# A decoder layer: banded attention moved from its own stage into the work of each tile, with the picks of a slot weighed first

## The chip, the cores and the metric

The kernel runs on one core of one Trainium2 chip. Times are device microseconds of one execution. The kernel before took 2399.73 us (median of 3 runs, 2398.41 to 2401.83). The profiled execution, from which all rows come, took 2401.81 us; its instructions span 2400.2 us.

## The reference, cut to what matters

One layer of a hybrid decoder over 512 tokens of width 1024, all float32. Two mixers run beside each other (banded attention with 16 query heads on 4 key heads, and an RWKV-7 recurrence); they are gated, added and projected. Cross-attention into 256 memory tokens follows, and then a feed-forward that picks 16 of 16384 experts for each token and head.

```python
xn = rms_norm(h, g_mix); proj = xn @ w_in
q, k = partial_rope(q), partial_rope(k)
# banded attention, blocks of 128: keys of this block and of the one before
s = einsum(q, k) * HEAD_DIM ** -0.5; s = where(valid, s, -1e30)
m = maximum(max(s), sink); p = exp(s - m)
denom = sum(p) + exp(sink - m); attn = (p / denom) @ v
mixed = sigmoid(gate_A) * attn + sigmoid(gate_B) * rwkv
h = h + mixed @ w_out
h = h + cross_attention(rms_norm(h), rms_norm(mem))
# PEER, per token and head: 16 best of 16x16 sums of two key scores
e = 16 expert numbers; gate = softmax(their scores)
act = gelu(einsum('cd,chkd->chk', xt, u[e]))
h = h + einsum('chk,chkd->cd', gate * act, v[e])
out = rms_norm(h, g_final)
```

## The kernel before, in words

Sequence tiles have 128 tokens; there are four (t = 0 to 3). The kernel has three stages with a barrier of all engines between them.

Stage one (up to about 382 us) projects the RWKV inputs and writes the chunk operands to DRAM.

Stage two (lines 589 to 927) projects q, k, v and the two gates (`fills`, line 626; 30 groups of products on PE at line 762), solves triangular systems on VectorE beside that, applies the rotary embedding, and stores the solve's result (line 656). Then it does the banded attention for all tiles at once, 32 units of two heads and 128 queries (`scores`, `turn_p`, `weigh` on PE, lines 767 to 803; `exps`, `evac_p` on ScalarE; `maxes`, `over_sum`, `gated` on VectorE; the reciprocals' diagonal on GpSimd, line 878). Four units are in flight, and each engine takes them in turn. SyncE stores gate B (line 660) and, as the tiles are done, the gated attention (line 663), waits for both, and the stage ends.

Stage three has a **prologue** and a **loop**. Every engine walks through the same written list of steps, each engine doing its part of a step and passing over the others. The prologue (line 1023) does the whole tail of tile 0: y, tw, xz, op (chunk operands), st (state), mean, cen, sq, var, on, g, fin (group norm and gating), out, res, turn, cq, cs, cexp, cturn, cw, co (cross-attention), qy (expert queries); beside them `mem_turn` and `kv` 0 to 5, which prepare keys and memory. Then come the scores and picks of the first units, and GpSimd starts the gathers.

The loop gathers experts. A unit `u` (32 of them) is 32 tokens and 4 heads, that is 16 picks; a **slot** is a pair of picks, `q` = 0 to 7. So a tile has 8 units, 64 slots. A pick is one indirect DMA on GpSimd (line 1255) of 128 rows of 8 KB into one of NS = 9 buffers. VectorE makes the dot products (`dot_pair`, line 1926), ScalarE Gelu and a 128x32 diagonal scaled with it (`weights`, lines 1668 and 1675), PE multiplies the second half of the rows with that diagonal (`weigh`, line 1507) and counts `v_used`, which gives the buffer back: GpSimd waits for it (line 1253) before the gather NS picks later.

In the same slots the tail of the next tile is spread (`early`, `spread`, lines 1034 to 1048, by the slot's number within the tile, 0 to 63). In a slot the orders are: on PE the steps of the slot and then `weigh`; on ScalarE `weights` and then the steps; on VectorE `dot_pair`, the search for the best keys (`top_of_keys`, `top_of_pairs`) where it is due, and then the steps. Each engine runs its list strictly in order. Every second unit the sums of a group are collected (`collect` on ScalarE, line 1687) and folded in (`gather_sum` on PE, line 1519), both ahead of that slot's `weigh`. The weights of the tail come in 512 KB pieces through a ring of three (line 1182), on SyncE's queue, which also carries `chunk_loads`, `gn_loads` (1536 KB: gated attention, gate B, bonus) and the token rows `xr` (line 1190).

## Time and profile before

| what | us |
|---|---|
| median of 3 runs | 2399.73 |
| the profiled execution | 2401.81 |
| its span, first to last instruction | 2400.2 |
| first chunk load of stage three is issued | 682.89 |
| first gather is issued | 866.69 |
| PE busy in the span | 1516.4 (63%) |
| VectorE busy | 1403.2 (58%) |
| ScalarE busy | 678.0 (28%) |
| GpSimd busy | 648.8 (27%) |
| bytes moved | 713.87 MB, of them 550.01 MB by the gathers |

The busy times are sums over stages that have different limits; the rows further down are taken from single stretches. A line's "idle before" is the time its engine stood still just ahead of it, with what ended the wait. The granted clock is that of TensorE as a share of 2.4 GHz; 0.5 is 1.2 GHz.

### The profile page before, as it was taken

Reading aid. Unit: us, or ns where it says so; the run is one execution under the profiler, and the core shown is the slowest. Engines: PE = TensorE matmul, PEld = TensorE weight load, DVE = VectorE, ACT = ScalarE, POOL = GpSimd, SP = SyncE. Lnnn points to the kernel's source line nnn. Section 1 sums busy time; section 2 is a strip of 40 time slices with the busy share of each in tenths; the row PEclk is TensorE's granted clock in tenths of the full one; section 3 lists DMA queues with packets and bytes.
Section 4 is the critical chain, followed back from the end, with each engine's and each line's share of the span. In section 5 each row is a group of like instructions: output and inputs, shape, how many; then the busy total and the mean of one; then the engine's idle time right before and its main releaser. Section 6 shows DMA issues by size and latency. Waiting matters only on the chain.

```text
span 2400.2 us, 26158 instructions
## 1 busy us (share of the span) xinstructions
PE 1516.4 (63%) x8919; PEld 732.4 (31%) x8919; DVE 1403.2 (58%) x3023; ACT 678.0 (28%) x1731; POOL 648.8 (27%) x599
## 2 busy tenths in 40 slices
PE   6888867999969746656545565654566563433433
PEld 3343423544755633223312231421223240000000
DVE  2546456981523057765466956556686656666663
ACT  2333430102531213332123324222333312322221
POOL 1110001100200023334243343333434324444442
PEclk9999978999989877778756786865786786555555
DMA  4333228112072589999999999999999999999996
GB/s 132 99 101 113 89 70 215 71 39 67 10 271 83 179 311 419 401 403 418 403 420 403 403 405 402 418 403 404 406 385 419 403 405 419 408 407 420 401 397 279
DMA packets 188448, 713.87 MB, mean 297 GB/s; under 512 B 47926, under 2 KB 90280, under 8 KB 121128
## 3 DMA queue, kind: packets, MB, share of 16 engines
q0 software_dynamic: 77696, 550.01, 57.0%
q1 hardware_dynamic: 110344, 162.04, 19.3%
q8 instruction: 68, 1.11, 0.2%
q14 instruction: 52, 0.43, 0.0%
q10 hardware_dynamic: 288, 0.27, 0.0%
HBM read 680.81 MB, written 31.46 MB: 297 GB/s over the span
## 4 chain that ended last, share of the span: by engine, by line
DMA 42%; PE 13%; DVE 8%; issue 3%; ACT 3%; SPq 1%; POOL 1%; ACTq 0%; DVEq 0%; POOLq 0%
DMA slots<-in_peer_uv,expert 37%; PE bank L1507 4%; DMA wring<-in_w_tail 4%; DVE slots L1926 3%; PE bank L1399 2%; PE bank L1519 1%; PE bank L1374 1%; ACT wdiag L1675 1%; PE bank L1439 1%; DVE tail L1790 1%; POOL slots L1255 1%; DMA pick<-in_peer_sub_keys 1%; PE bank L1484 1%; DMA tail<-solve_dram 0%; ACT gel L1668 0%
## 5 line engine op out<-in xcount | busy, mean ns | idle before, releaser
L1926 DVE CUSTOM_DVE_ANT_0 slots<-slots,xr 128x1024 f32<-128x1024 f32 x512 | 620.8, 1224 | 500.0 <-DMA slots<-in_peer_uv,expert 492.4
L1255 POOL DMA_INDIRECT slots<-in_peer_uv,expert x512 | 578.3, 1129 | 1117.1 <-PE bank L1507 804.2
L1507 PE MATMUL bank<-slots,wdiag 128*32 128x512 f32 x2048 | 402.9, 850 | 482.4 <-ACT wdiag L1675 479.6
L1668 ACT ACTIVATE gel<-dots 128x2 f32<-128x2 f32 x256 | 51.9, 203 | 851.4 <-DVE dots L1926 851.0
L1507 PEld LDWEIGHTS bank<-slots,wdiag 128*32 128x32 f32 x2048 | 52.5, 127 | 703.8 <-ACT wdiag L1675 672.5
L1399 PE MATMUL bank<-tail,wring 128*128 128x128 f32 x1280 | 183.2, 306 | 52.9 <-DMA wring<-in_w_tail 51.1
L1399 PEld LDWEIGHTS bank<-tail,wring 128*128 128x128 f32 x1280 | 171.6, 217 | 105.4 <-issue 53.8
L762 PE MATMUL bank<-xnT,wr 128*128 128x512 f32 x416 | 182.3, 597 | 17.7 <-DMA wr<-in_w_in 17.7
L338 PE MATMUL bank<-xnT,w 128*128 128x512 f32 x384 | 175.7, 616 | 0.0
L1675 ACT ACTIVATE wdiag<-gid,gel 128x32 f32<-128x32 f32 x512 | 136.7, 314 | 24.3
L1519 PE MATMUL bank<-hres,cst 128*32 128x512 f32 x64 | 56.9, 1045 | 128.3 <-ACT hres L1687 128.3
L762 PEld LDWEIGHTS bank<-xnT,wr 128*128 128x128 f32 x416 | 79.3, 191 | 118.5 <-issue 96.1
L338 PEld LDWEIGHTS bank<-xnT,w 128*128 128x128 f32 x384 | 76.2, 200 | 101.8 <-issue 101.8
L578 DVE TENSOR_TENSOR mats<-bank,cst 128x512 f32<-128x512 f32 x32 | 22.1, 691 | 91.4 <-PE bank L370 91.4
L310 POOL DMA_DIRECT2D w<-in_w_in x24 | 21.9, 918 | 183.8 <-PE bank L338 156.4
L895 DVE TENSOR_REDUCE mx<-bank 128x2 f32<-128x512 f32 (+1 forms) x32 | 19.9, 623 | 83.3 <-PE bank L776 83.3
L1374 PE MATMUL bank<-wring,tail 128*128 128x512 f32 x128 | 63.4, 634 | 5.4 <-DMA wring<-in_w_tail 5.4
L735 DVE TENSOR_TENSOR ti<-ti,upd 128x63 f32<-128x63 f32 (+31 forms) x63 | 63.1, 1002 | 2.2
L1668 ACT ACT_TABLE_LOAD x49 | 62.9, 1283 | 1.1
L1519 PEld LDWEIGHTS bank<-hres,cst 128*32 128x32 f32 x64 | 8.6, 159 | 170.0 <-ACT hres L1687 148.5
L733 DVE TENSOR_TENSOR upd<-ti,lo 128x63 f32<-128x63 f32 (+31 forms) x63 | 56.4, 895 | 2.3 <-DMA lo<-low_dram 0.5
L878 POOL TENSOR_TENSOR upd<-cst,rec 128x256 f32<-128x256 f32 x32 | 19.6, 612 | 137.5 <-DVE rec L905 137.5
(290 smaller groups left out, 2098.0 us busy)
## 6 DMA issues: line engine op xcount, KB each, us to landing
wring<-in_w_tail SPq DMA_DIRECT2D x128, 512.0 KB, 9.1
tail<-solve_dram SPq DMA_DIRECT2D x7, 2304.0 KB, 12.2
w<-in_w_in POOLq DMA_DIRECT2D x24, 512.0 KB, 4.9
wr<-in_w_in SPq DMA_DIRECT2D x5, 2048.0 KB, 8.1
solve_dram<-tok SPq DMA_DIRECT2D x32, 256.0 KB, 2.9
xr<-xf_dram SPq DMA_DIRECT2D x64, 128.0 KB, 9.4
slots<-in_peer_uv,expert POOLq DMA_INDIRECT x512, 17.3
solve_dram<-mats SPq DMA_DIRECT2D x16, 384.0 KB, 3.1
```

Source lines behind the costliest of these rows:

```text
L338: mm = nc.tensor.matmul(bank[(3 * k + t) % 2][:, :], w3[:, k, t, d, :], xnT[:, d, :], start=(d == 0), stop=(d == KD - 1))
L733: follow(nc.vector.tensor_tensor(u, ti[:, 0:r, j:j + 1].broadcast_to([P, r, c]), lo[:, j:j + 1, j + 1:].broadcast_to([P, r, c]), ALU.mult))
L735: follow(nc.vector.tensor_tensor(ti[:, 0:r, j + 1:], ti[:, 0:r, j + 1:], u, ALU.subtract))
L762: mm = nc.tensor.matmul(bank[i % 2][:, :], w[:, d, g * P:(g + 1) * P], xnT[:, d, :], **st)
L1255: pool.indirect_dma_start(slot(n), None, peer_uv, bass.IndirectOffsetOnAxis(ap=expert[:, at:at + 1], axis=0)).then_inc(row_in[n % NS], 16)
L1374: mm = nc.tensor.matmul(bank[5 + f][:, :], mix_t[:, d * P:(d + 1) * P], wring[:, n % RING, f * 512:(f + 1) * 512], start=(d == 0), stop=(d ...
L1399: mm = nc.tensor.matmul(bank[b][:, i % 2 * P:(i % 2 + 1) * P], wring[:, n % RING, d * P:(d + 1) * P], xnT[:, d, :], start=(d == 0), stop=( ...
L1507: mm = nc.tensor.matmul(bank[f][32 * c:32 * c + 32, :], wdiag[:, at % 4, k, :], slot(2 * at + k)[:, D + f * 512:D + (f + 1) * 512], start= ...
L1519: mm = nc.tensor.matmul(bank[2 + f][32 * j:32 * j + 32, :], sum4, hres[:, g // 4 % 2, f * 512:(f + 1) * 512], start=False, stop=(j == 3), ...
L1668: nc.scalar.activation(gel[:, at % 4, :], dots[:, at % 4, :], ACT.Gelu).then_inc(gel_done, 1)
L1675: ins = nc.scalar.activation(wdiag[:, at % 4, k, :], gid[:, u % 2, 2 * q + k, :], ACT.Copy, scale=gel[:, at % 4, k:k + 1])
L1926: nc.vector.tensor_tensor_reduce(u_row, u_row, xr[:, g % 2, :], 1.0, 0.0, ALU.mult, ALU.add, dots[:, at % 4, k:k + 1]).then_inc(dot_done, 1)
```

## The change

Stage two ends without attention: it stores q, k, v and gate A of each tile into a new DRAM array (24 transfers and more after `roped` and `f_evac` 22) and, after the last fill, gate B, on whose landing it doesn't wait; that wait stands in stage three, ahead of the load of `w_kv`.

Attention is done tile by tile in stage three, as four items `i` of four heads each, in six steps: `as` (scores with the band mask, PE), `am` (maxima on VectorE, exponentials on ScalarE), `ar` (reciprocal on VectorE, scaling on ScalarE), `at` (transposes on PE, copies on ScalarE), `aw` (weighing on PE), `ag` (gating on VectorE). Tile 0's are woven into the prologue, where `mem_turn` and `kv` move later. Those of tile 1 stand in its slots 0 to 9, those of tiles 2 and 3 in slots 50 to 59 of the tile ahead. The other steps of the tail begin later and stand closer (qy two to a slot). A load of 1536 KB for attention is added per tile and `gn_loads` goes down to 1024 KB. The gathers have NS = 8 buffers. The expert queries `qp` have one buffer. On PE `weigh(u, q)` stands ahead of the slot's steps. `top_of_pairs` and `exps` of unit u + 1 move to q = 0 of unit u, `exps` on ScalarE ahead of `collect`; `gates` go to q = 2, `top_of_keys` to q = 4. The product of gate and identity (128x512, once a unit) becomes a 128x16 gate, and ScalarE multiplies Gelu with the gate in two more 128x1 instructions a slot, ahead of the diagonal.

```diff
+            sp.wait_ge(roped, 10)
+            for t in range(TT):
+                sp.dma_start(att_dram[t, :, 0].rearrange("p (m c) -> p m c", c=P), qk[:, 0:8, columns(t)]).then_inc(att_stored, 16)
+                for s in range(2):
+                    if t + s < TT:
+                        sp.dma_start(att_dram[t + s, :, 1, 0:512].rearrange("p (m s c) -> p m s c", m=2, s=2)[:, :, 1 - s],
+                                     qk[:, 8:10, columns(t)]).then_inc(att_stored, 16)
+                        sp.dma_start(att_dram[t + s, :, 1, 768 - 256 * s:1024 - 256 * s], vt[:, t, :]).then_inc(att_stored, 16)
+            sp.dma_start(att_dram[0, :, 1, 0:512].rearrange("p (m s c) -> p m s c", m=2, s=2)[:, :, 0],
+                         qk[:, 8:10, columns(0)]).then_inc(att_stored, 16)
+            sp.dma_start(att_dram[0, :, 1, 512:768], vt[:, 0, :]).then_inc(att_stored, 16)
+            sp.wait_ge(f_evac, 22)
...
+                sp.dma_start(att_dram[t, :, 2].rearrange("p (m c) -> p m c", c=P), mix[:, :, columns(t)]).then_inc(att_stored, 16)
...
+            sp.wait_ge(att_stored, 16 * (TT + 4 * TT - 2 + 2 + TT))
             sp.wait_ge(f_evac, len(fills))
             for t in range(TT):
-                sp.dma_start(gn_dram[t, :, 1].rearrange("p (m c) -> p m c", c=P), gate_b[:, :, t * P:(t + 1) * P]).then_inc(mixes_stored, 16)
-            for t in range(TT):
-                sp.wait_ge(o_used, NU - 4 * (TT - 1 - t))
-                sp.dma_start(gn_dram[t, :, 0].rearrange("p (m c) -> p m c", c=P), mix[:, :, t * P:(t + 1) * P]).then_inc(mixes_stored, 16)
-            sp.wait_ge(ti_stored, 16 * 4 * TT)
-            sp.wait_ge(mixes_stored, 16 * 2 * TT)
+                sp.dma_start(gn_dram[t, :, 0].rearrange("p (m c) -> p m c", c=P), gate_b[:, :, columns(t)]).then_inc(gates_stored, 16)
...
-            for u in range(NU + 4):
-                if u < NU:
-                    scores(u)
-                if 3 <= u < NU + 3:
-                    turn_p(u - 3)
-                if u >= 4:
-                    weigh(u - 4)
...
-    NS = 9
+    NS = 8
...
+    prologue = [("y", 0), ("diag", 0), ("diag", 1), ("as", 0), ("tw", 0), ("y", 1), ("am", 0), ("xz", 0), ("xz_add", 0), ("tw", 1),
+                ("op", 0), ("ar", 0), ("at", 0), ("as", 1), ("xz", 1), ("xz_add", 1), ("op", 1), ("am", 1), ("aw", 0), ("st", 0), ("st_add", 0),
+                ("ag", 0), ("st", 1), ("st_add", 1), ("ar", 1), ("at", 1), ("as", 2), ("mean", 0), ("mean", 1), ("g", 0), ("cen", 0), ("sq", 0),
+                ("cen", 1), ("var", 0), ("aw", 1), ("am", 2), ("on", 0), ("sq", 1), ("var", 1), ("ag", 1), ("ar", 2), ("at", 2), ("as", 3),
+                ("fin", 0), ("g", 1), ("aw", 2), ("am", 3), ("on", 1)]
+    prologue += each("out", 0, 1, 2, 3) + [("ag", 2), ("ar", 3), ("at", 3), ("mem", 0), ("aw", 3), ("ag", 3), ("fin", 1), ("mem", 1)]
+    prologue += each("out", 4, 5, 6, 7) + [("mem_turn", 0), ("res", 0), ("square", 0), ("kv", 0), ("scale", 0), ("kv", 1), ("turn", 0), ("gain", 0)]
+    prologue += [("kv", 2)] + each("cq", 0, 1, 2, 3) + [("kv", 3), ("kv", 4), ("kv", 5),
         ("cs", 0), ("cs", 1), ("cmax", 0), ("cexp", 0), ("cmax", 1), ("cexp", 1), ("cnorm", 0), ("cturn", 0), ("cnorm", 1), ("cturn", 1),
         ("cw", 0), ("cw", 1)] + each("co", 0, 1, 2, 3) + [("res", 1), ("square", 1), ("scale", 1), ("turn", 1), ("gain", 1), ("xf", 0)]
...
+    attend = {0: [("as", 0), ("am", 0)], 1: [("ar", 0)]}
+    for i in range(4):
+        attend[2 * i + 2] = [("at", i)] + ([("as", i + 1), ("am", i + 1)] if i < 3 else [])
+        attend[2 * i + 3] = [("aw", i), ("ag", i)] + ([("ar", i + 1)] if i < 3 else [])
+    early = {1: attend, 2: {n - 14: attend[n] for n in attend}}
+    early[2].update({-4: [("y", 0), ("diag", 0)], -3: [("tw", 0)], -2: [("xz", 0)], -1: [("xz_add", 0), ("op", 0)]})
...
-    spread = {7: [("st", 0)], 8: [("st_add", 0), ("st", 1)], 9: [("st_add", 1)], 10: [("mean", 0), ("mean", 1)],
...
+    spread = {9: [("y", 1), ("diag", 1)], 10: [("tw", 1)], 11: [("xz", 1)], 12: [("xz_add", 1), ("op", 1)],
+              13: [("st", 0)], 14: [("st_add", 0), ("st", 1)], 15: [("st_add", 1), ("mean", 0), ("mean", 1)],
+              16: [("cen", 0), ("sq", 0), ("cen", 1), ("var", 0)], 17: [("g", 0), ("sq", 1), ("on", 0), ("var", 1)],
+              18: [("fin", 0), ("g", 1), ("on", 1), ("out", 0)], 19: [("fin", 1), ("out", 1), ("out", 2)], 20: [("out", 3), ("out", 4)],
...
+    for n in range(7):
+        spread[42 + n] = [("qy", 2 * n + 1), ("qy", 2 * n + 2)]
...
+        if q == 2 and u + 2 < UNITS:
+            out_.append((0, "scores", u + 2))
...
             chunk_loads(0, 0)
+            att_load(0)
             chunk_loads(0, 1)
+            sp.dma_start(sink[:, :], attn_sinks.partition_broadcast(P)).then_inc(sink_in, 16)
             sp.dma_start(mem_s, mem.rearrange("b (t p) d -> p (b t) d", p=P)).then_inc(mem_in, 16)
-            sp.dma_start(w_kv, w_kv_cross[0].rearrange("(k p) c -> p k c", p=P)).then_inc(kv_in, 16)
...
+            sp.wait_ge(gates_stored, 16 * TT)
+            sp.dma_start(w_kv, w_kv_cross[0].rearrange("(k p) c -> p k c", p=P)).then_inc(kv_in, 16)
...
+                    for a in range(2):
+                        for h in range(2):
+                            hb = halves(h)
+                            nc.tensor.matmul(to[h][:, a], q_t[hb, 4 * pp + 2 * g2 + a, :], k_t[hb, pp, 2 * P - width:2 * P],
+                                             start=(a == 0), stop=False, skip_group_check=True)
+                    for h in range(2):
+                        nc.tensor.matmul(to[h], ident_b[:, :], band[:, :, 2 * P - width:2 * P], start=False, stop=True,
+                                         skip_group_check=True).then_inc(bank_full[bank_at(what, i, t)[h]], 1)
...
+                        for a in range(2):
+                            for s in range(1 if t == 0 else 2):
+                                mm = nc.tensor.transpose(bank[b][:, (2 * a + s) * P:(2 * a + s + 1) * P], pr[:, 2 * h + a, s * P:(s + 1) * P], ident)
+                        mm.then_inc(bank_full[b], 1)
...
+                        for n, s in enumerate(tiles):
+                            for a in range(2):
+                                at = 2 * a + (0 if t == 0 else s)
+                                mm = nc.tensor.matmul(bank[b][halves(a), h * P:(h + 1) * P], v_t[:, s, kv], prT[:, h, at * P:(at + 1) * P],
+                                                      start=(n == 0), stop=(n == len(tiles) - 1), skip_group_check=True)
+                    mm.then_inc(bank_full[b], 1)
...
+                    weigh(u, q)
                     for t, what, i in steps_at(u, q):
                         step(t, what, i)
-                    weigh(u, q)
...
+                if what == "am":
+                    width = P if t == 0 else 2 * P
+                    act.wait_ge(att_max, 4 * t + i + 1)
+                    nc.scalar.activation(att_s[:, i % 2, 4, :], att_s[:, i % 2, 2, :], ACT.Exp)
+                    for h in range(2):
+                        b = bank_at("as", i, t)[h]
+                        for a in range(2):
+                            n = 2 * h + a
+                            ins = nc.scalar.activation(pr[:, n, 0:width], bank[b][:, a * 256:a * 256 + width], ACT.Exp,
+                                                       bias=att_s[:, i % 2, 1, n:n + 1], accum_out=att_s[:, i % 2, 3, n:n + 1])
+                        ins.then_inc(bank_read[b], 1)
...
+                    act.wait_ge(att_rec, 4 * t + i + 1)
+                    for n in range(4):
+                        ins = nc.scalar.activation(pr[:, n, 0:width], pr[:, n, 0:width], ACT.Copy, scale=att_s[:, i % 2, 5, n:n + 1])
...
+                    act.wait_ge(gate_ready, u + 1)
+                act.wait_ge(gel_done, at + 1)
+                for k in range(2):
+                    ins = nc.scalar.activation(gg[:, at % 4, k:k + 1], gel[:, at % 4, k:k + 1], ACT.Copy,
+                                               scale=gate[:, u % 2, 2 * q + k:2 * q + k + 1])
+                ins.then_inc(gg_ready, 1)
                 if at >= 4:
                     act.wait_ge(v_used, 2 * (at - 3))
-                act.wait_ge(gel_done, at + 1)
+                act.wait_ge(gg_ready, at + 1)
                 for k in range(2):
-                    ins = nc.scalar.activation(wdiag[:, at % 4, k, :], gid[:, u % 2, 2 * q + k, :], ACT.Copy,
-                                               scale=gel[:, at % 4, k:k + 1])
+                    ins = nc.scalar.activation(wdiag[:, at % 4, k, :], sum4, ACT.Copy, scale=gg[:, at % 4, k:k + 1])
...
+                    if q == 0 and 1 <= u and u + 1 < UNITS:
+                        exps(u + 1)
...
-                    if q == 7 and u + 2 < UNITS:
-                        exps(u + 2)
...
+                if what == "am":
+                    pp, g2, width = i // 2, i % 2, (P if t == 0 else 2 * P)
+                    mx, nmx, sd = (att_s[:, i % 2, n, :].rearrange("p (h a) -> p h a", h=2) for n in range(3))
+                    for h in range(2):
+                        b = bank_at("as", i, t)[h]
+                        full(dve, b, t, "as", i)
+                        ins = nc.vector.tensor_reduce(mx[:, h, :], bank[b][:, :].rearrange("p (a s) -> p a s", a=2)[:, :, 0:width], AX, ALU.max)
+                    att_after(ins)
+                    of = slice(2 * pp, 2 * pp + 2)
+                    sinks = lambda x: x[:, :].rearrange("p (k g) -> p k g", g=4)[:, of, 2 * g2:2 * g2 + 2]
+                    att_after(nc.vector.scalar_tensor_tensor(out=nmx, in0=mx, scalar=-1.0, in1=sinks(nsink), op0=ALU.mult, op1=ALU.min))
+                    nc.vector.tensor_tensor(sd, sinks(sink), nmx, ALU.add).then_inc(att_max, 1)
+                elif what == "ar":
+                    dve.wait_ge(att_exp, 4 * t + i + 1)
+                    att_after(nc.vector.tensor_tensor(att_s[:, i % 2, 5, :], att_s[:, i % 2, 3, :], att_s[:, i % 2, 4, :], ALU.add))
+                    nc.vector.reciprocal(att_s[:, i % 2, 5, :], att_s[:, i % 2, 5, :]).then_inc(att_rec, 1)
+                elif what == "ag":
+                    b = bank_at("aw", i, t)[0]
+                    full(dve, b, t, "aw", i)
+                    m0 = 4 * (i // 2) + i % 2
+                    v = mix_t.rearrange("p (m c) -> p m c", m=KD)[:, m0:m0 + 3:2, :]
+                    nc.vector.tensor_tensor(v, bank[b][:, 0:2 * P].rearrange("p (h c) -> p h c", h=2), v, ALU.mult).then_inc(bank_read[b], 1)
...
-                nc.vector.scalar_tensor_tensor(
-                    out=gid[:, u % 2, :, :], in0=expd[:, :].rearrange("p (k t) -> p k t", t=1).broadcast_to([P, TOPK, 32]),
-                    scalar=rsum[:, 0:1], in1=sum4.rearrange("p (k t) -> p k t", k=1).broadcast_to([P, TOPK, 32]),
-                    op0=ALU.mult, op1=ALU.mult).then_inc(gid_ready, 1)
+                nc.vector.tensor_scalar(gate[:, u % 2, :], expd[:, :], rsum[:, 0:1], None, ALU.mult).then_inc(gate_ready, 1)
...
-            gates(0)
+                gates(u)
...
-                    if q == 1 and u + 1 < UNITS:
+                    if q == 0 and 1 <= u and u + 1 < UNITS:
+                        top_of_pairs(u + 1, found[u + 1])
+                    if q == 2 and 1 <= u and u + 1 < UNITS:
                         gates(u + 1)
-                    if q == 3 and u + 2 < UNITS:
+                    if q == 4 and u + 2 < UNITS:
                         found[u + 2] = top_of_keys(u + 2)
                     if q == 3 and u % 8 == 0 and u > 0:
                         finish(u // 8 - 1)
-                    if q == 7 and u + 2 < UNITS:
-                        top_of_pairs(u + 2, found[u + 2])
```

## Rows read from the trace of the kernel before

**Rows 1.** Page, DMA issues: median us from issue to landing.

```profile
slots<-in_peer_uv,expert POOLq DMA_INDIRECT x512, 17.3
```

**Rows 2.** Stretches: busy PE, PEld, DVE, ACT, POOL; PEclk, DMA share, GB/s.

```profile
682.90:866.70 183.80, 134.12 (x1194) 102.51 (x1194) 38.81 (x93) 42.83 (x91) 0.01 (x1) 0.86 0.54 197
866.70:2400.20 1533.50, 798.79 (x5784) 332.79 (x5784) 981.94 (x2286) 435.24 (x1225) 578.24 (x512) 0.69 0.99 402
...
1782.00:1787.00 5.00, 5.00 (x18) 1.78 (x17) 2.47 (x4) 0.00 (x0) 2.31 (x2) 1.00 0.67 235
2054.00:2060.00 6.00, 0.21 (x4) 0.21 (x8) 5.05 (x9) 3.05 (x7) 1.11 (x2) 0.50 1.01 300
2080.00:2120.00 40.00, 15.27 (x81) 2.54 (x80) 27.82 (x67) 8.75 (x28) 16.42 (x16) 0.59 1.01 420
```

**Rows 3.** Timeline of SP, end of stage two: start us, us, instruction.

```profile
534.11 30.43 SPq L656 DMA_DIRECT2D solve_dram<-ti  x16
585.85 3.93 SPq L660 DMA_DIRECT2D gn_dram<-gate_b  x4
...
682.89 0.36 SPq L1145 DMA_DIRECT2D tail<-solve_dram  x1
```

**Rows 4.** Instructions of line 663, with first and last start.

```profile
L663 SPq DMA_DIRECT2D gn_dram<-mix x4: 372/372/372, 648.7 to 678.6; - x4
```

**Rows 5.** Timeline of PE in the prologue, and the first gather.

```profile
691.68 1.97 PE L1271 MATMUL bank<-tail 64*64 64x64 f32 x32 [13.69 <-DMA tail<-solve_dram]
...
717.08 0.44 PE L1461 MATMUL bank<-cst,pick 128*128 128x128 f32 x2 [0.82 <-DMA pick<-in_peer_sub_keys]
...
721.84 1.97 PE L1334 MATMUL bank<-tail 64*64 64x64 f32 x32
...
730.20 3.62 PE L1481 MATMUL bank<-qp,slots 128*128 128x256 f32 x16
...
866.69 1.04 POOL L1255 DMA_INDIRECT slots<-in_peer_uv,expert  x1 [194.34 <-DVE expert L1900]
```

**Rows 6.** Timeline, slot 11 of tile 2, and GpSimd's wait nearby.

```profile
1738.55 0.48 DVE L1850 MAX8 top<-sc 128x8 f32<-128x128 f32 x2
...
1738.97 0.53 ACT L1675 ACTIVATE wdiag<-gid,gel 128x32 f32<-128x32 f32 x2
...
1742.29 2.08 PE L1355 MATMUL bank<-tail,cst 128*128 128x512 f32 x2 [5.80 <-ACT tail L1563]
...
1744.30 1.94 PE L1507 MATMUL bank<-slots,wdiag 128*32 128x512 f32 x8
...
1745.11 1.28 ACT L1668 ACT_TABLE_LOAD   x1
...
1746.40 0.20 ACT L1668 ACTIVATE gel<-dots 128x2 f32<-128x2 f32 x1
...
1784.38 0.93 POOL L1255 DMA_INDIRECT slots<-in_peer_uv,expert  x1 [15.40 <-PE bank L1507]
```

**Rows 7.** Timeline of PE: attention units of stage two, and prologue.

```profile
598.40 0.38 PE L776 MATMUL bank<-band,ident_b 128*128 128x512 bf16 x1
598.61 1.05 PE L786 MATMUL bank<-upd,pr 128*128 128x128 f32 x8
...
703.34 1.96 PE L1281 MATMUL bank<-slots 64*64 64x128 f32 x32 [1.68 <-DVE tail L1759]
...
792.22 1.11 PE L1418 MATMUL bank<-cst,tail 128*128 128x128 f32 x4 [3.34 <-ACT tail L1603]
```

**Rows 8.** Groups by line: busy us, mean ns | idle before, releaser.

```profile
L1926 DVE CUSTOM_DVE_ANT_0 slots<-slots,xr 128x1024 f32<-128x1024 f32 x512 | 620.8, 1224 | 500.0 <-DMA slots<-in_peer_uv,expert 492.4 <-ACT gel L1668 3.3 <-DVE tail L1776 1.3
...
L843 ACT ACTIVATE pr<-bank,nmx 128x256 f32<-128x256 f32 x48 | 22.3, 469 | 32.6 <-DVE sd L899 32.6
...
L895 DVE TENSOR_REDUCE mx<-bank 128x2 f32<-128x512 f32 x24 | 16.6, 691 | 26.3 <-PE bank L776 26.3
...
L1603 ACT ACTIVATE tail<-tail,cx 128x256 f32<-128x256 f32 x16 | 6.9, 494 | 0.1
```

300 lines of the change are left out of this document (112 added, 188 removed).

## The prediction

> **What bounds the kernel now.** I read the stretches first, then the timeline at the two ends of each stage, then one slot of the loop engine by engine. The kernel falls into three parts with different limits. Up to 682.9 us stage two runs; its last 97 us are the attention units, during which nothing but attention runs: gate B's stores are issued at 585.85 us, and the last store of gated attention at 678.6, with the next stage's first load at 682.89 [rows 3, 4]. The prologue takes 183.8 us at a DMA share of 0.54 and PE busy 134 [rows 2]: chains of PE, ScalarE and VectorE, PE first. The loop, from the first gather to the end, takes 1533.5 us at a DMA share of 0.99 and 402 GB/s, and in a stretch with no tail work 420 GB/s at 1.01 [rows 2]. So the loop is bound by its bytes: all engines wait for gathers (VectorE idles 500 us ahead of its dot products, 492 of it for them [rows 8]). A gather lands 17.3 us after its issue [rows 1]. One moves 550.01 MB / 512 = 1.074 MB, 2.56 us at 420 GB/s, so some 6.8 of the 9 buffers are in flight and 2.2 are being used. That stock hides slow slots: it is used up once, where GpSimd waited 15.4 us for a buffer [rows 6] and the DMA share fell to 0.67 at 235 GB/s with two or three in flight [rows 2]. The other losses are the loads of token rows: 300 GB/s at a full share [rows 2]; they stay.
>
> **Stage two.** The attention goes. After the last fill SyncE issues gate B (585.85 + 3.93 = 589.8) and the barrier follows; between the last store's landing and the first load some 0.7 us pass. First load at 590.5: a gain of 92.4 us. The new stores (24 and more) start when rotary is done, about 531 us, and take some 14 us at gate B's 1 us each or below; the solve's stores then need their 30.4 us [rows 3], to about 576, under the last fills. If they queue badly this costs up to 6 us.
>
> **Prologue.** Two things. First, tile 0's attention. Its first scores need the attention load and the sinks, which stand third and fourth in the queue; the first chunk lands 8.8 us after its issue [rows 3, 5], and 6.3 MB in all take some 18 to 19, so PE, which stood at `tw` at 11.5, waits some 7 us. PE's own work for an item is about 3.7 us (by the 1.05 us of four 128-column products and the 1.11 of four transposes [rows 7]), 15 in all, most in gaps where PE waited for the norm. Walking the new list with the old durations, the second half of `out` starts 5 us later than before; I bound this at -5 and +12. It cannot be much less, since ahead of it the wait for the keys (717.08 [rows 5]) is already taken out. Second, `mem_turn` (717.08 to 721.84, 4.8 us) and `kv` 0 to 3 (4 x 3.62 [rows 5] = 14.5) used to fill PE's waits in the norm; now they stand behind it in a stretch where PE has no gaps: +19.3. Sum +24.3. First gather at 866.7 - 92.4 + 24.3 = 798.6.
>
> **Loop, bytes.** Per tile 1 to 3 the attention load adds 1.57 MB and gn loses 0.52: 3.15 MB / 420 GB/s = +7.5.
>
> **Loop, the attention's slots.** Here is the choice on which the sign hangs. With `weigh` first, the steps of a slot start on PE only after ScalarE's `weights` of the same slot, and ScalarE's next `weights` come only after its part of the steps, which waits for PE. The engines form a ring. Slot 11 of tile 2 shows how such a ring runs: from dots done (1738.55) over the diagonal, VectorE, `sq`, PE's `var` (2.08), a table load (1.28) to Gelu at 1746.40 it took 7.9 us [rows 6], where two gathers need 5.1. From dots done, a slot with `at`, `as`, `am` (type A) costs:
> - `weights`: 0.95 today [rows 6], two more 128x1 instructions at Gelu's 0.20, overlapped, and a wait: 1.35.
> - `weigh`: 1.94 [rows 6] at half clock, half of that at full: 1.5. Issue gap 0.3.
> - `at`: eight transposes, 2 x 1.11 [rows 7] = 2.2.
> - `as`: four products of 256 columns at 3.62/8 = 0.45 [rows 5], two masks at 0.38 [rows 7] partly under them: 2.5.
> - `am` on VectorE: a 0.69 maximum [rows 8] behind the last bank, two small ones and waits: 1.6 (the first maximum runs under the mask).
> - `am` on ScalarE: 0.2 + 4 x 0.47 [rows 8] + 0.1 = 2.2, then Gelu's table, 1.28 [rows 6] (the exponential's is loaded while it waits): 3.5.
>
> Sum 13.0. A slot with `aw`, `ag`, `ar` (type B): 1.35 + 1.5 + 0.3 + eight products 2.1 [rows 7] + `ag` 0.45 + reciprocal 0.4 = 6.1, then VectorE's dots 2.4 [rows 8] = 8.5 (ScalarE's four scalings, 4 x 0.49 [rows 8], end at 8.1). The ten slots: 10.8 (no `at`), 3.5, 3 x 21.5, 6 (`at` alone), 8.1 = 92.9 us. The DMA needs 51.2 for their 20 gathers, and in slots 50 to 59 hardly anything else is queued. The excess is 41.7. The stock takes some of it: of 8 buffers 2 are in use, and with two or three in flight the share was 0.67 [rows 2], so I let 3 be needed; 3 are stock, or 7.7 us. Idle DMA 34.0 a tile; at full clock and tighter waits the block is 82 (idle 23), at half clock throughout 105 (idle 46). PE has more work here than in the plain stretch with its clock of 0.59 [rows 2], so I lean to the faster end: 30, 90 for three tiles, bounds 60 and 138.
>
> **ScalarE's table, rule and row.** The row shows Gelu 1.29 us after its table load began, with no gap [rows 6]. The Trainium skill (ScalarE: Activation LUTs, What ACT_TABLE_LOAD costs) adds a drain of 1380 ns to each 1283 ns load. By it a type A slot and slot 0 would be 1.38 longer, 4 x 3 x 1.38 = 17 us on the sum (2462); by the row nothing. A load that follows idle ScalarE could hide a drain, so I leave it a chance of 0.04.
>
> **PE's half rows.** Thirty-two 64x64 products of 128 columns took 1.96 us, 0.06 each, against 0.13 a record for full ones [rows 7]. The Trainium skill (TensorE: Matmul & The Clock Gate, Part 3: Packing small matmuls) says that tiles in other row groups run beside each other; the trace agrees. `as` alternates two row halves, so by the rule its 1.8 would be 0.9: 12 x 0.9 = 11 us less (2434). That lies within the bounds.
>
> **Loop, the rest.** (a) `y` to `fin` stand closer and behind `weigh`: slots 16 to 19 put key search (5.8), `cen`, the 3.35 us reciprocals and `fin` in some 33 us of VectorE against 25 of DMA work. +10 in all, bounds 0 and 30. (b) At the 15 changes of group, `exps` now waits for `ctop` (about 2.3 us after the dots) and runs 2.1 us ahead of `collect`, so PE's `gather_sum` and `weigh` come 4.1 later. With one buffer fewer, that is 2.6 gathers less in flight, to about 2: +5, bounds 0 and 15. (c) Weighing first gives a pair back sooner by PE's steps of its own slot; where the DMA is full that is worth nothing, as in the plain stretches. (d) The 128x512 gate product goes from VectorE: hidden, 0. (e) `scores` for the next tile wait for qy 15, one slot earlier: 0.
>
> **Sum.** Loop 1533.5 + 7.5 + 90 + 10 + 5 = 1646.0. End 798.6 + 1646.0 = 2444.6 by the span, +1.6 for what lies around it; the profiled execution is 2.1 above the median, so 2444. Own range 2405 to 2490.
>
> **Rivals.**
> 1. The ring doesn't bind and the loop stays full: faster. Place: slots 0 to 9 and 50 to 59. For it speaks that in tile 2 slots of 7 to 8 us left the DMA full; against it, that those had other bytes queued and were not ten in a row. It decides at A + B below 16.9 us (block 79, idle 20 a tile): then the loop's loss, 67 us with the bytes, equals the 68 won. With no idle at all the time is 2444 - 105 = 2339; half-way 2390. Chance 0.18.
> 2. Both cancel: within 0.2%, 2395 to 2405. Chance 0.06.
> 3. Eight buffers are too few everywhere: the share falls to 0.95 in all 1480 us of loop, +74 on the bytes, 2518. For it: `weights` is 0.4 longer and one buffer is gone. Against: in plain stretches 6.8 are in flight, and the share falls only at two or three. Chance 0.08.
> 4. The drain, 2462: 0.04.
> 5. That `weigh` first has no effect of its own, so that only the attention's ring in either order counts: the ring with PE's steps ahead would be 9 + 5 us instead of 21.5, so this order can't be neutral; if it were, the time is rival 1's. Within its 0.18.
>
> My forecast has 0.64. This measurement can tell 0.2% (4.8 us) from nothing. Faster 0.18, same 0.06, slower 0.76. The range for 8 in 10 reaches down into rival 1 and leaves rival 3 out: 2375 to 2490.
>
> **What would show it.** Stage three's first load near 590 us and the first gather near 799; in the attention's slots dot pairs 13 and 8 us apart, the DMA share there near 0.55, GpSimd waiting for PE, ScalarE's exponentials waiting for VectorE and PE; 420 GB/s elsewhere. It is wrong if dots stay 5 to 6 us apart there, if the share in plain stretches is below 1, or if the prologue takes under 190 or over 220 us.

## The result, and the profile after

The changed kernel took 2491.96 us (median of 4 runs, 2485.2 to 2493.9) against 2400.78 us of the kernel before on the same chip: a ratio of 1.037, 95% interval 1.036 to 1.039. It is slower, as forecast, but by 91 us where 44 were forecast, and 2 us above the top of the range. The predicted time of 2444 us was wrong.

The page of the kernel after: span, PE's clock and the DMA engines in 40 slices, VectorE's dots with the idle time ahead of them, and the gathers' time from issue to landing.

```profile
span 2488.9 us, 26473 instructions
...
PEclk9999979997798668878756788876678877655555
DMA  4343226146326769999869999996999999999997
...
L1913 DVE CUSTOM_DVE_ANT_0 slots<-slots,xr 128x1024 f32<-128x1024 f32 x512 | 615.4, 1223 | 335.5 <-DMA slots<-in_peer_uv,expert 329.0
...
slots<-in_peer_uv,expert POOLq DMA_INDIRECT x512, 12.5
```

The DMA row has three dents among its nines (7 and 6, 8 and 6, and a 6): the attention of tiles 1, 2 and 3. VectorE waits 329 us for gathers where it waited 492 [rows 8], and a gather lands 12.5 us after its issue, not 17.3 [rows 1]. That second figure is not the dents' mark: it is a median over all 512 gathers, and with eight buffers alone in the kernel before (below) it is 14.3 already.

Stretches of the kernel after: length, busy PE, PEld, DVE, ACT, POOL, then PEclk, DMA share, GB/s. First the three blocks of attention slots, then plain stretches of tiles 1, 2 and 4, then the loop.

```profile
828.00:925.00 97.00, 47.46 (x313) 22.13 (x312) 40.53 (x104) 47.87 (x129) 18.84 (x20) 0.63 0.70 266
1180.00:1286.00 106.00, 56.76 (x332) 30.04 (x332) 40.40 (x105) 46.45 (x131) 22.14 (x24) 0.65 0.75 278
1625.00:1726.00 101.00, 55.21 (x332) 28.81 (x332) 40.34 (x104) 46.38 (x131) 21.95 (x24) 0.69 0.76 282
925.00:1180.00 255.00, 151.00 (x1130) 75.90 (x1125) 162.93 (x385) 98.49 (x290) 83.83 (x76) 0.81 0.98 392
1296.00:1625.00 329.00, 187.87 (x1505) 90.43 (x1501) 206.33 (x490) 126.71 (x377) 112.81 (x103) 0.77 1.00 400
2138.00:2489.00 351.00, 139.52 (x640) 21.65 (x640) 212.34 (x491) 114.60 (x386) 127.13 (x122) 0.56 0.95 384
815.40:2488.90 1673.50, 875.47 (x6192) 379.23 (x6192) 982.41 (x2370) 639.65 (x1934) 549.85 (x512) 0.70 0.93 369
```

Ten slots of attention last 97, 106 and 101 us, and no engine is busy for more than 57 us of any of them. That is the mark of a ring: nobody is the bound, everybody waits in turn. The loop grew from 1533.5 [rows 2] to 1673.4 us, and its share fell from 0.99 to 0.93.

The two ends of the prologue after, in the timelines of SP, DVE, PE and POOL: start us, us, instruction, and in brackets the idle time before it with its releaser.

```profile
585.50 3.95 SPq L665 DMA_DIRECT2D gn_dram<-gate_b  x4
590.42 0.83 SPq L1020 DMA_DIRECT2D tail<-solve_dram  x1
591.61 0.90 SPq L1035 DMA_DIRECT2D tail<-att_dram  x1
...
601.39 1.97 PE L1197 MATMUL bank<-tail 64*64 64x64 f32 x32 [16.62 <-DMA tail<-solve_dram]
611.94 0.17 DVE L1935 TENSOR_SCALAR nsink<-sink 128x16 f32<-128x16 f32 x1 [20.52 <-DMA sink<-in_attn_sinks]
612.26 1.23 PE L1162 MATMUL bank<-tail 64*128 64x128 f32 x8 [8.89 <-DVE nsink L1935]
...
815.45 1.05 POOL L1141 DMA_INDIRECT slots<-in_peer_uv,expert  x1 [300.13 <-DVE expert L1890]
```

Stage three's first load is at 590.42 against 682.89 [rows 3], the first gather at 815.45 against 866.69 [rows 5]. So the three parts changed by -92.5, +41.2 (183.8 to 225.0) and +139.9 (1533.5 to 1673.4), together +88.7 us of span (2400.2 to 2488.9; the rounded parts add up to 88.6).

### The profile page after: what moved, and what is told of

Read it like the earlier page. It is cut to its first block, busy times and chain, and to the rows that moved or that the text cites. A ratio compares the mean times of both kernels' runs of the same rounds, so it can differ in the third digit from the quotient of the medians.

```text
span 2488.9 us, 26473 instructions
## 1 busy us (share of the span) xinstructions
PE 1517.8 (61%) x8871; PEld 722.6 (29%) x8871; DVE 1356.5 (55%) x2909; ACT 853.6 (34%) x2312; POOL 599.0 (24%) x566
## 4 chain that ended last, share of the span: by engine, by line
DMA 24%; PE 23%; ACT 10%; DVE 10%; issue 5%; POOL 2%; another core or an unknown queue 0%; ACTq 0%; SPq 0%; DVEq 0%; POOLq 0%
DMA slots<-in_peer_uv,expert 15%; DMA wring<-in_w_tail 9%; PE bank L1437 7%; DVE slots L1913 4%; PE bank L1325 4%; ACT wdiag L1637 2%; ACT gg L1630 2%; POOL slots L1141 2%; PE bank L1449 2%; PE bank L1300 1%; ACT L1625 1%; PE bank L1187 1%; ACT tail L1482 1%; PE bank L1207 1%; PE bank L1174 1%
## 5 line engine op out<-in xcount | busy, mean ns | idle before, releaser
L1141 POOL DMA_INDIRECT slots<-in_peer_uv,expert x512 | 549.9, 1074 | 1392.8 <-PE bank L1437 944.1
L1437 PE MATMUL bank<-slots,wdiag 128*32 128x512 f32 x2048 | 444.2, 895 | 613.2 <-ACT wdiag L1637 612.8
L1325 PE MATMUL bank<-tail,wring 128*128 128x128 f32 x1280 | 176.2, 299 | 74.3 <-DMA wring<-in_w_tail 73.4
L1325 PEld LDWEIGHTS bank<-tail,wring 128*128 128x128 f32 x1280 | 165.1, 210 | 106.8 <-issue 66.7
L1637 ACT ACTIVATE wdiag<-cst,gg 128x32 f32<-128x32 f32 x512 | 136.6, 313 | 24.3 <-ACT gg L1630 1.1
L1630 ACT ACTIVATE gg<-gel,gate 128x1 f32<-128x1 f32 x512 | 122.8, 287 | 10.6 <-ACT gel L1625 0.4
L781 POOL TENSOR_TENSOR rope_tmp<-qk,cos_t 128x512 f32<-128x512 f32 x10 | 18.5, 1851 | 238.7 <-ACT qk L764 139.0
L1574 ACT ACTIVATE qp<-bank 128x256 f32<-128x256 f32 x32 | 12.3, 384 | 177.0 <-PE bank L1325 177.0
L1716 DVE TENSOR_REDUCE att_s<-bank 128x2 f32<-128x512 f32 (+1 forms) x32 | 18.5, 618 | 94.6 <-PE bank L1165 94.5
## 6 DMA issues: line engine op xcount, KB each, us to landing
slots<-in_peer_uv,expert POOLq DMA_INDIRECT x512, 12.5
```

What stands on the lines that cost most here:

```text
L1141: pool.indirect_dma_start(slot(n), None, peer_uv, bass.IndirectOffsetOnAxis(ap=expert[:, at:at + 1], axis=0)).then_inc(row_in[n % NS], 16)
L1325: mm = nc.tensor.matmul(bank[b][:, i % 2 * P:(i % 2 + 1) * P], wring[:, n % RING, d * P:(d + 1) * P], xnT[:, d, :], start=(d == 0), stop=( ...
L1437: mm = nc.tensor.matmul(bank[f][32 * c:32 * c + 32, :], wdiag[:, at % 4, k, :], slot(2 * at + k)[:, D + f * 512:D + (f + 1) * 512], start= ...
L1630: ins = nc.scalar.activation(gg[:, at % 4, k:k + 1], gel[:, at % 4, k:k + 1], ACT.Copy, scale=gate[:, u % 2, 2 * q + k:2 * q + k + 1])
L1637: ins = nc.scalar.activation(wdiag[:, at % 4, k, :], sum4, ACT.Copy, scale=gg[:, at % 4, k:k + 1])
```

## The experiments

A loop's length is the span less the first gather, read from one profiled execution; a measured time is the median of all executions of that kernel. "A slots" do `as`, `am` and `at`; "B slots" do `aw`, `ag` and `ar`. A "block" is the ten slots of one tile's attention, measured from the starts of VectorE's dots (96.9, 106.0 and 101.3 us in the kernel after).

### One edit each, on the kernel after or before

Steps first (the kernel after with the order of the kernel before):

```diff
-                    weigh(u, q)
                     for t, what, i in steps_at(u, q):
                         step(t, what, i)
+                    weigh(u, q)
```

> The changed kernel with one edit: PE does the tail's step of a slot ahead of the slot's two picks, as the kernel before does. Theory A, a ring in the attention slots: with the picks first, the scores of a head group wait for the weights of the same slot's picks, VectorE's maxima wait for the scores, ScalarE's exponentials for the maxima, and ScalarE's weights of the next slot stand behind these exponentials, so a slot with scores takes 12 us and one without 9 us. With the step first the scores don't wait for the picks: the three stretches of attention fall from about 100 us to 60 to 75 us each, and the run to 2370 to 2420 us. Theory B, the attention slots are long by the sum of work on VectorE and ScalarE or by transfers, whatever PE's order: 2470 to 2500 us. Theory C, only the first slot of a tile's attention suffers (PE several slots late): 2450 to 2470 us.

Measured: 2373.2 us, ratio to the kernel before 0.987 (0.985 to 0.989). The order alone is worth 118.8 us, and turns a loss of 91 into a gain of 28. The loop takes 1557.3 us, 116.1 less; the blocks take 64.7, 64.3 and 63.4 us. Theory A holds. What VectorE waited for in the loop, first after, then with steps first (total us, times, longest):

```profile
DVE att_s L1716 <- PE bank L1165: 92.2, 12, 18.6
DVE tail L1731 <- PE bank L1187: 83.0, 12, 10.2
```

```profile
DVE att_s L1716 <- PE bank L1165: 45.3, 8, 8.3
DVE tail L1731 <- PE bank L1187: 6.7, 2, 3.4
```

`ag` (L1731) waited 12 times for `aw` (L1187), once in every B slot of the loop, and hardly at all once PE does `aw` ahead of the picks. In numbers of slots, from the starts of VectorE's dots (us from slot to slot, tile 1, slots 2 to 8):

```
after                        14.6  9.4  9.0  9.4  11.1  9.4  7.9
steps first                  11.9  3.2 10.3  3.1   9.3  3.1  8.0
scores ahead                  8.4 13.8  6.3 11.0   3.9 13.3  7.9
scores and turns ahead       11.9  9.4  6.3  9.4   8.0  9.4  7.9
all of attention ahead       11.9  3.2 10.3  3.1   9.1  3.1  8.0
```

The reverse edit, picks first in the kernel before:

> The kernel before with one edit: PE weighs the two picks of a slot ahead of the tail's step of that slot. Theory A (the picks' wait matters only where a step of PE is answered by VectorE and ScalarE within the same slot, which the tail before hardly has): 2395 to 2415 us. Rival: the order costs by itself, since every step of the tail comes late by the picks' wait: 2425 us or more, and then a good part of the changed kernel's 91 us isn't attention's.

Measured: 2401.1 us, ratio 0.9998 (0.9988 to 1.0008). In that kernel the order has no price. It costs 119 us in the changed kernel, with attention's steps in the loop; the changed kernel without them was run in one order only (below).

Eight buffers in the kernel before (the ninth's memory stays set aside):

```diff
-    NS = 9
+    NS = 8
```

> The kernel before with 8 buffers for gathered rows in place of 9. Theory A: the buffers are filled one behind another and a load of 1 MB takes 2.6 us, so the eighth costs little where the picks are used in time: 2400 to 2412 us. Rival (eight are too few everywhere, a share of the DMA engines of 0.95 in place of 0.99): 2450 to 2480 us.

Measured: 2410.0 us, ratio 1.0033 (1.0022 to 1.0044), loop 1539.7, +6.2. The third rival (+74) is out. The prologue of this execution took 187.7 us, 3.9 more than before, though none of its steps was changed: single executions can differ by that much, and smaller terms below are to be read with that in mind.

The kernel after without attention's steps in the loop (in `steps_at`; the step `fin` then waits for the load in place of `aw`):

```diff
+        out_ = [s for s in out_ if s[1] not in ("as", "am", "ar", "at", "aw", "ag")]
```

> The changed kernel without attention's steps in the loop (scores, maxima, exponentials, norm, turn, weigh and gating of tiles 1 to 3 left out; their loads of 1.5 MB a tile stay, tile 0's attention stays in the prologue). Theory A: the three stretches of attention hold about 108 us of the loop's 140 us of growth, which all goes: 2375 to 2395 us. Rival (the growth is spread over the loop by eight buffers, by the denser tail or by the place of the keys' work): 2430 to 2470 us.

Measured: 2367.0 us, 8 below the expected range, loop 1552.7. That is only 4.6 less than with steps first: in that order attention in the loop is all but free (this kernel still has the picks first, which by the run above has no price where attention isn't in the loop). What is left of the loop's growth, 19.2 us, isn't that of attention's steps; their loads stay in it. The ten slots of each block take 53.3, 62.0 and 62.4 us here.

### Which step closes the ring

Three kernels keep picks first but move some steps ahead of them: `as`; `as`, `at` and `scores`; these and `aw`. The first:

```diff
+                    for t, what, i in steps_at(u, q):
+                        if what in ("as",):
+                            step(t, what, i)
                     weigh(u, q)
                     for t, what, i in steps_at(u, q):
-                        step(t, what, i)
+                        if what not in ("as",):
+                            step(t, what, i)
```

> The changed kernel (picks first) with one kind of step moved ahead of the picks: the scores. Transposes, weighing of values and the rest stay behind. Theory A (every step of PE that VectorE or ScalarE answers in the same slot closes the ring, so freeing one kind is of little use while ScalarE's copy of the transposes stands in the same slot and VectorE's gating in the next): five slots of a block lose 2 to 3 us each, 2440 to 2465 us. Theory B (the scores alone close it, by the maxima and exponentials behind them): 2375 to 2400 us.

> The changed kernel with the scores, the transposes and the keys' scores ahead of the picks; the weighing of values and the rest of the tail stay behind. Theory A (every step that is answered in the same slot closes a ring of its own: the slots with scores are free now, the four slots with the weighing of values, which VectorE's gating waits for, stay at 8 to 9 us): 2395 to 2420 us. Rival (those slots alone don't bind, since the buffers carry them over): 2370 to 2382 us, as with all steps ahead.

> The changed kernel with all of attention's steps and the keys' scores ahead of the picks; the rest of the tail stays behind them. It differs from the run with scores and transposes ahead (2444.7 us) by the weighing of values alone. Theory A (that step, which VectorE's gating waits for ahead of its next dots, keeps four slots of a block at 9.4 us against 3.1 us): 2372 to 2382 us, and these slots at 3 us. Rival (other steps of the tail in the same slots hold it): 2420 us or more.

Measured: scores ahead 2460.4 us (as theory A had it in the total, but not slot by slot: the A slots lost 2.7 to 7.2 us and the B slots behind them grew by 1.6 to 4.4, as the table shows); scores and turns ahead 2444.7 (above both expectations: the B slots were worth more than I put); all of attention ahead 2394.7 (above the expected 2372 to 2382, far below the rival's 2420). So from 2492.0 us: scores and turns give 47.3, `aw` 50.0, and the tail's other steps 21.5, which makes the 118.8. The B slots go from 9.4 to 3.1 with `aw` alone, as the table shows. The last term sits elsewhere: the slot with the first scores of tiles 2 and 3 lasts 21.6 and 20.2 us with the tail behind the picks, 15.1 and 13.0 with it ahead. That is 13.7 of the 21.5 us, and the loops of the two profiled executions differ by 13.4; the one with the tail behind was 5.8 us faster than its kernel's median.

The timeline of the kernel after around a B slot (tile 3's), by engines:

```profile
1698.60 0.60 ACT L1500 ACTIVATE tail<-bank 128x512 f32<-128x512 f32 x1 [0.25 <-PE bank L1174]
...
1702.88 1.22 DVE L1913 CUSTOM_DVE_ANT_0 slots<-slots,xr 128x1024 f32<-128x1024 f32 x1
...
1703.62 0.21 ACT L1482 ACTIVATION_READ_ACCUMULATOR tail<-bank,att_s 128x1 f32 x1
1703.93 1.28 ACT L1625 ACT_TABLE_LOAD   x1
1705.23 0.20 ACT L1625 ACTIVATE gel<-dots 128x2 f32<-128x2 f32 x1
1705.46 0.48 ACT L1630 ACTIVATE gg<-gel,gate 128x1 f32<-128x1 f32 x2
1706.04 0.53 ACT L1637 ACTIVATE wdiag<-cst,gg 128x32 f32<-128x32 f32 x2
1706.62 1.94 PE L1437 MATMUL bank<-slots,wdiag 128*32 128x512 f32 x8 [6.36 <-ACT wdiag L1637]
1708.49 1.98 PE L1187 MATMUL bank<-tail 128*64 128x128 f32 x16
1710.51 0.42 DVE L1731 TENSOR_TENSOR tail<-bank,tail 128x256 f32<-128x256 f32 x1 [6.40 <-PE bank L1187]
...
1711.16 1.23 DVE L1913 CUSTOM_DVE_ANT_0 slots<-slots,xr 128x1024 f32<-128x1024 f32 x1
1711.25 1.71 ACT L1491 ACTIVATE tail<-tail,att_s 128x256 f32<-128x256 f32 x4 [4.68 <-DVE att_s L1725]
1713.57 0.20 ACT L1625 ACTIVATE gel<-dots 128x2 f32<-128x2 f32 x1 [0.61 <-DVE dots L1913]
```

It is read downwards as one chain: ScalarE's exponentials of the slot before (to 1703.83), table, Gelu, `gg`, `wdiag`, the picks, `aw`, then `ag`, and only then the next dots. No gap in it is over 0.3 us. This slot's dots end at 1704.10, before the table is there, and hold up nothing. `aw` needs nothing of this slot either: its last operand, ScalarE's copy of the transposes (L1500), was done at 1699.20. It stands behind the picks by PE's order alone. The brackets say who lost what: PE 6.36 us, VectorE 6.40, ScalarE 4.68.

The slot with the first scores, tested by beginning attention of tiles 2 and 3 at slot 52 instead of 50, in both orders (the next tile's solve keeps its slots 60 to 63, so that 60 and 61 hold steps of both):

```diff
-    early = {1: attend, 2: {n - 14: attend[n] for n in attend}}
+    early = {1: attend, 2: {n - 12: attend[n] for n in attend}}
```

> The changed kernel (picks first) with the attention of tiles 2 and 3 begun two slots later (slot 52 of the tile before instead of 50). Theory A: the first scores of these tiles come while PE is several slots late by the query projections' weights (9.85 us of waiting at 1183.06), and VectorE's maxima make VectorE and ScalarE wait for all of it, which costs 12 to 16 us a tile beyond the ring; two slots later PE has caught up, so slot 50 falls from 25.5 and 21.8 us to 10 us or less, and the run to 2462 to 2478 us. Rival (the first scores take as long wherever they stand, 20 us or more in slot 52): 2486 to 2498 us.

> The kernel with PE's step first and the sinks first (2369 us), with the attention of tiles 2 and 3 begun two slots later. Theory A: its slot 50 takes 13 to 15 us against 5 to 6 us before; later it costs 4 to 8 us less a tile, part of which the full DMA engines give back: 2358 to 2366 us. Rival (these slots are carried by the buffers in this order, or attention now meets the next tile's solve in slots 60 to 63): 2367 to 2375 us.

Measured: with picks first 2478.5 us (2473.3 to 2487.2), 13.4 less and half a microsecond above the expected range. Slot 50 fell from 25.5 and 21.8 to 7.6 us, and slot 52, which now has the first scores, took 12.5 and 12.4. But part of the delay only moved: slot 51 rose from 2.6 to 12.1 and 11.1, and slots 50 to 63 together fell only from 127.0 to 124.1 us and from 122.3 to 120.4. The profiled execution was the slowest of its four (2487.2 us); its loop is 3.5 us shorter where the median is 13.4 lower, so that late scores are the cause is supported, not settled. With steps first and the sinks first it is a loss, above both expectations: 2378.3 us against 2369.0. Slot 61, where attention now meets the next tile's solve, rose from 2.3 to 6.4 and 5.8 us; but slots 50 to 63 together are only 3.1 and 1.2 us longer, so that most of the 9.3 us has no owner. What PE is late by in slot 50 stands in its timeline after, and VectorE's wait behind it:

```profile
1183.06 3.75 PE L1325 MATMUL bank<-tail,wring 128*128 128x128 f32 x16 [9.85 <-DMA wring<-in_w_tail]
...
1201.74 2.08 PE L1162 MATMUL bank<-tail 64*128 64x256 f32 x8
...
1204.19 1.29 DVE L1716 TENSOR_REDUCE att_s<-bank 128x2 f32<-128x512 f32 x2 [18.63 <-PE bank L1165]
```

Until then PE could be several slots late at no cost. With the first `am`, VectorE and ScalarE wait for it and inherit the whole delay.

### The prologue, term by term

All on the kernel with steps first, whose prologue is also 225.0 us (first gather 816.0).

```diff
+            sp.dma_start(sink[:, :], attn_sinks.partition_broadcast(P)).then_inc(sink_in, 16)
             chunk_loads(0, 0)
             att_load(0)
             chunk_loads(0, 1)
-            sp.dma_start(sink[:, :], attn_sinks.partition_broadcast(P)).then_inc(sink_in, 16)
```

> The kernel with PE's step first in a slot (2373 us), with the attention sinks' small load asked for ahead of the 2304 KB and 1536 KB loads that it stood behind. Theory A: PE's wait of 8.6 us for the sinks at tile 0's first scores was on the path: first gather 6 to 9 us earlier, run at 2364 to 2368 us. Rival: the next chunk's or attention's own loads are as late as the sinks, and the wait only changes its name: 2370 to 2375 us.

Measured: 2369.0 us, between the two expectations, ratio 0.987 (0.984 to 0.990), first gather 807.0. Stage two ended 0.3 us earlier, so 8.7 of the 9.0 us are the sinks'.

```diff
+    prologue = [s for s in prologue if s[0] not in ("as", "am", "ar", "at", "aw", "ag")]
```

The waits for attention's steps of tile 0 go too (`mem_turn` waited for four of its banks). Its load and the sinks' stay where they were, and VectorE still waits for the sinks ahead of all its steps (20.80 us).

> The kernel with PE's step first in a slot (2373 us, first gather at 816.0 us, 225.0 us after stage two's end), without the attention of tile 0 in the prologue. What is read is the first gather. Theory A: of the prologue's growth of 41.2 us, 19.3 us are the keys' transposes and the first four cross-attention projections, which no longer lie in PE's gaps, and about 22 us are attention itself (7 to 9 of them the wait for the sinks): first gather at 792 to 797 us, run at 2348 to 2356 us. Rival: attention beyond the wait for the sinks lies in gaps that tile 0's chain has anyway, and the rest comes from elsewhere: first gather at 804 to 809 us.

Measured: 2347.7 us, first gather 795.4, prologue 204.7. So tile 0's attention costs 20.3 us. In the full kernel 8.7 of them went with the sinks asked for first; the other 11.6 are put down to its own chain as what is left.

The same kernel with `mem`, `mem_turn` and `kv` in the order of the kernel before:

```diff
-("mem_turn", 0), ("res", 0), ("square", 0), ("kv", 0), ("scale", 0), ("kv", 1), ("turn", 0), ("gain", 0)]
+("mem", 1), ("xz", 1), ("xz_add", 1), ("op", 1), ("mem_turn", 0), ("st", 0), ("st_add", 0), ("st", 1), ("st_add", 1),
...
+("kv", 0), ("var", 0), ("on", 0), ("sq", 1), ("var", 1), ("kv", 1), ("fin", 0), ("g", 1), ("kv", 2), ("on", 1)]
```

> The kernel without the attention of tile 0, and with the memory's norm and transposes and the six projections back at the places that they have in the kernel before. Theory A: the prologue takes what it took before, 184 us, first gather at 773 to 777 us, run at 2328 to 2338 us; the step from the last kernel is 19 us. Rival (these projections wait for their weights, asked for at the same place after stage two, or the gaps were filled by something else): a step of under 10 us.

Measured: 2339.1 us, prologue 196.7 (788.5 less 591.8). The step is 8.0 us, the rival's "under 10", not my 19. And 12.9 us over the kernel before were left without an owner.

And attention's load and the sinks' behind the others, with VectorE's wait for the sinks behind the prologue:

```diff
             chunk_loads(0, 0)
-            att_load(0)
             chunk_loads(0, 1)
-            sp.dma_start(sink[:, :], attn_sinks.partition_broadcast(P)).then_inc(sink_in, 16)
...
             sp.dma_start(gfin[:, :], g_final.rearrange("(a d) -> a d", a=1).partition_broadcast(P)).then_inc(gfin_in, 16)
+            sp.dma_start(sink[:, :], attn_sinks.partition_broadcast(P)).then_inc(sink_in, 16)
+            att_load(0)
...
+            for what, i in prologue:
+                step(0, what, i)
             dve.wait_ge(sink_in, 16)
```

> The kernel without the attention of tile 0 and with the keys' work at the places of the kernel before (first gather 196.7 us after the first chunk's load, against 183.8 us in the kernel before), with attention's load of tile 0 (1536 KB) and the sinks behind all other loads of the prologue. Theory A: the 12.9 us are these loads ahead of the second chunk, the memory and the weights, and most of them goes: first gather 184 to 188 us after the first chunk's load, 776 to 780 us. Rival (a lower granted clock or stage two's last stores do it): 193 us or more.

Measured: 2330.9 us, first gather 775.8, prologue 185.7. Theory A: 11.0 us were the two loads ahead of the others, with VectorE's wait for the sinks. What the load of 1.5 MB costs alone was not measured; the wait alone ended 22.3 us after the first load in the kernel before this one (614.10 less 591.81), which would be 612.4 here, where VectorE's first sum on PE's products came at 610.09. PE's first product on the second chunk, and the first transposes of the keys, with attention's load second, and with it last:

```profile
612.86 1.27 PE L1196 MATMUL bank<-slots 64*64 64x64 f32 x32 [3.19 <-DMA slots<-solve_dram]
636.79 0.69 PE L1386 MATMUL bank<-cst,pick 128*128 128x128 f32 x2
```

```profile
606.81 1.09 PE L1196 MATMUL bank<-slots 64*64 64x64 f32 x32
628.12 0.69 PE L1386 MATMUL bank<-cst,pick 128*128 128x128 f32 x2
```

In the full kernel, with steps first and the sinks first, the load moves behind the second chunk's, and in a second run the first scores as well:

```diff
             chunk_loads(0, 0)
-            att_load(0)
             chunk_loads(0, 1)
+            att_load(0)
```

```diff
-("diag", 1), ("as", 0), ("tw", 0), ("y", 1), ("am", 0), ("xz", 0), ("xz_add", 0), ("tw", 1),
+("diag", 1), ("tw", 0), ("y", 1), ("xz", 0), ("xz_add", 0), ("tw", 1), ("as", 0), ("am", 0),
```

> The kernel with PE's step first and the sinks first, with attention's load of tile 0 (1536 KB) behind the second chunk's instead of ahead of it. Theory A (in the run with the keys' work early and no attention of tile 0, the prologue was still 12.9 us longer than before, and the second chunk's first product came 5.6 us later than the first one's delay explains in part; attention's load ahead of the second chunk is its reason): first gather 3 to 6 us earlier than the 807.0 us of the sinks' run, run at 2362 to 2366 us. Rival (the scores of tile 0 stand in PE's queue ahead of that product and now wait for the same bytes): 2367 to 2372 us.

> The kernel with PE's step first, the sinks first and attention's load of tile 0 third (2370.9 us, first gather at 815.2 us, its first scores waited 7.22 us for that load), with these scores and their maxima behind the second chunk's second product. Theory A: the wait is filled with the solve's work, and the chunk isn't late any more: first gather at 800 to 806 us, run at 2360 to 2368 us. Rival (attention's own chain of four head groups then ends later and the gate of the first half waits for it): first gather at 810 us or more, 2369 us or more.

Measured: the load third gives 2370.9 us and the first gather at 815.2, worse than with the sinks alone, since PE's in-order queue has the scores ahead of the second chunk (they waited 7.22 us). With the scores moved behind that chunk's products as well, 2366.5 us, ratio 0.985 (0.983 to 0.987), first gather 807.9. That beats both kernels by 1.5% and 5%, but isn't told apart from the run with the sinks first (2369.0, overlapping intervals), and its first gather is no earlier: the 11 us aren't had back.

### The keys' work

```diff
-                    if q == 0 and 1 <= u and u + 1 < UNITS:
-                        top_of_pairs(u + 1, found[u + 1])
-                    if q == 2 and 1 <= u and u + 1 < UNITS:
+                    if q == 1 and u + 1 < UNITS:
                         gates(u + 1)
-                    if q == 4 and u + 2 < UNITS:
+                    if q == 3 and u + 2 < UNITS:
                         found[u + 2] = top_of_keys(u + 2)
...
+                    if q == 7 and u + 2 < UNITS:
+                        top_of_pairs(u + 2, found[u + 2])
```

and on ScalarE `exps(u + 2)` at the end of slot 7 instead of `exps(u + 1)` in slot 0.

> The kernel with PE's step first in a slot (2373 us; its loop is 23.8 us longer than that of the kernel before, its last tile, which has neither tail nor attention beside it, 351.6 us against 344.6 us), with the work on the keys at the slots of the kernel before: names of a unit in slot 7 two units ahead, its exponentials behind them, its gates in slot 1. Theory A: a part of the loop's growth is these turns (exponentials ahead of the collecting of a group): 2350 to 2367 us, and the last tile near 345 us. Rival (the last tile is longer by ScalarE's two further operations in each slot, 0.29 us each, which stay): 2370 to 2377 us, last tile at 350 us or more.

Measured: 2390.9 us, 17.7 slower, outside both expectations. From the first gather to the first dots of the second tile it takes 436.2 us against 416.9; the three blocks of attention take 69.7, 70.1 and 70.1 us against 64.7, 64.3 and 63.4; the last tile 347.5 against 351.6. The new places cost 4 us in a tile with nothing beside it and save 5 to 7 in each block.

## Why the prediction was wrong

| term | forecast | measured |
| --- | --- | --- |
| stage two | -92.4 | -92.5 |
| tile 0's attention | +5 | +20.3 (sinks 8.7, the rest 11.6) |
| keys' transposes and `kv` | +19.3 | +8.0 |
| attention's and the sinks' loads ahead of the others, with VectorE's wait for the sinks | 0 | +11.0, and 1.9 unsplit |
| attention in the loop, picks first | +90 | +120.7 (order 116.1, steps 4.6) |
| eight buffers | within the others | +6.2 |
| bytes, denser tail, turns | +22.5 | +13.0 |
| sum | +44.4 | +88.6 |

**Stage two** held: first load at 590.42, forecast 590.5.

**Prologue.** Forecast 208 us, measured 225.0, above the 220 named as the point where it would be wrong. The failing step is the walk that gave tile 0's attention 5 us, bounded at 12; it measures 20.3. The wait for the sinks itself was seen (7 us forecast, 8.89 measured), but most of it was taken as made up later on, where asking for the sinks first takes 8.7 us off the end. And the sum has no term for what the new loads do to those behind them: attention's 1.5 MB stands ahead of the second chunk, the memory and the weights. With the sinks' load that is 11.0 us, put at nothing without a reason. The keys' term was too large by 11; that the projections found new gaps in PE's work is likely, not shown.

**The ring** was the right mechanism, and its sign and place were forecast. B slots were put at 8.5 and took 9.4; A slots at 13.0 and took 9.0 to 12.1, once 14.6; a pair at 21.5, measured 18.4 to 21.5, once 24.0. The block of 92.9 us came out as 96.9 in tile 1, in part by luck: there its three A slots took 4.3 us less than forecast and its first slot 4.2 more. Three steps of that term failed.

The first is the slot with the first scores, put at 10.8 us because it has no `at`: it lasted 15.0 in tile 1, and 25.5 and 21.8 in tiles 2 and 3. The walk started each block with PE in step with the others; PE came in late.

The second is what the DMA engines need in a block, put at 51.2 us since hardly anything but its 20 gathers (21.5 MB) was thought to be queued. By the rows above (rate times length) the blocks moved 25.8, 29.5 and 28.5 MB. So the share there was 0.70 to 0.76, not 0.55, and without attention's steps the same slots take 53.3, 62.0 and 62.4 us.

The third is the refund: 7.7 us a block for rows already in the buffers, then 4 more by judgement (30 in place of 34). Against the kernel without attention's steps in the loop, the three blocks are 126.5 us longer and the loop 120.7, so 5.8 us came back in all, 1.9 a block where 11.7 were forecast. The forecast was 278.7 of blocks less 153.6 of transfers less 35.1 of refund, 90; measured are 304.2 less 177.7 less 5.8, 120.7. Against steps first the blocks differ by 32.2, 41.7 and 37.9 us, 111.8 in all, and the loop by 116.1: between the two orders nothing comes back. These loops are of one execution each, and executions differ by a few us, so 5.8 isn't told from nothing. That a stock used up has to be filled again, in stretches where the DMA engines are full anyway, would explain it; this is argued, not tested.

**Rivals.** The first (no ring, 2339 to 2390) is what the other order does: 2373 us. For this order it fell, and so did the second (both cancel). The third fell by the run with eight buffers; its price had a slip, as a share of 0.95 in place of 0.99 is 62 us of 1480, not 74. In the fifth, the ring with steps ahead was put at 9 + 5 us; it measures 8.6 to 11.9 + 3.1. The fourth is out: in the rows above, the table load ends at 1705.21 and Gelu starts at 1705.23, while ScalarE had work until 1703.83, just ahead of the load. The Trainium skill (ScalarE: Activation LUTs, What ACT_TABLE_LOAD costs) adds a drain of 1380 ns; no such time stands here.

**PE's half rows.** A head group's eight score records took 2.08 us at one extreme (1201.74, above) and 1.13 at the other (863.55, steps first); both occur in both orders, with values between. I had used 1.8, by a row of full-height products. Working from the Trainium skill (TensorE: Matmul & The Clock Gate, Part 3: Packing small matmuls), by which tiles in other row groups run beside each other, I had estimated 0.9. The shorter measured time, 1.13, is nearer to that.

**The rest of the loop**, 19.2 us with the buffers against 22.5, came out near, but not in its parts, so the nearness is luck: the turns, put at +5, save time beside attention, and 13.0 us weren't split further. The DMA share in plain stretches, which would be a sign of being wrong if below 1, was 0.98, 1.00 and, with the kernel's end in it, 0.95.

## What to carry to other kernels

When one engine does two kinds of work in a slot, ask of each whether another engine answers it before that engine's next main step. Such work goes ahead of everything that waits for the same engines in this slot; work nobody answers at once went either side at no price in the kernel before (2401 against 2402 us), but beside attention it was worth 21.5 us even so. Price a ring from the state in which it is entered (how many slots late is each engine?), count all the bytes that are moved beside it, expect little refund from buffers when the transfers are the bound elsewhere, and when a large load is put in front of others, move all their arrival times before walking the chain.

## What the hardware showed

- A load of 16 numbers for each partition, queued fourth behind 6.3 MB, made VectorE wait 20.52 us; asked for first, it put the first chunk's product off by 0.2 us and brought the first gather 8.7 us forward.
- The ring's links were themselves slower. In tile 1's block the granted clock was 0.63 after and 0.76 with steps first (0.77 in the same slots before). The sixteen records of an `aw` took 1.85 to 1.98 us in all twelve B slots after, and 1.09 in all twelve with steps first, as at 1.2 and 2.4 GHz. PE was busy for 47 of 97 us in the one and 41 of 65 in the other; that this idleness is the clock's reason wasn't tested, and how much of the 118.8 us the clock holds was not split off. Stretches of steps first and of scores and turns ahead, tile 1:

```profile
829.00:894.00 65.00, 40.55 (x305) 20.00 (x304) 40.78 (x103) 46.97 (x130) 19.73 (x18) 0.76 0.91 354
```

```profile
827.00:909.00 82.00, 47.68 (x329) 22.34 (x325) 40.42 (x104) 47.27 (x129) 22.37 (x20) 0.62 0.81 310
```
